# Attention on one core: probabilities transposed and multiplied one query tile later, in four slots

**Profiler page.** How to read it: one execution, slowest core, us unless ns; L and a number is a source line. 1 busy time by engine, 2 the same in 40 slices (tenths; PEclk the granted TensorE clock), 3 DMA queues, 4 the chain that set the end, 5 groups by cost and what they waited for, 6 DMA issues and landing times. The chain is left out here.

```text
span 2765.9 us, 36427 instructions
## 1 busy us (share of the span) xinstructions
PE 2611.4 (94%) x13264; PEld 2208.0 (80%) x13264; DVE 1158.5 (42%) x2233; ACT 853.3 (31%) x1575; POOL 419.6 (15%) x891
## 2 busy tenths in 40 slices
PE   7999999998998899899869899997989999999998
PEld 6888888887786887777757688886768888888887
DVE  4333333323321421577744576665433333333333
ACT  4322222222311422455433444442332211122112
POOL 3444444442000213100001011011000000000000
PEclk9999999999999899999989999999989999999999
DMA  4211111101521321121143201101433111121111
GB/s 154 69 60 47 59 47 53 53 25 51 183 107 60 108 77 63 54 58 55 47 132 120 73 24 47 55 27 43 157 116 112 47 45 46 45 61 45 38 53 68
DMA packets 72671, 192.57 MB, mean 70 GB/s; under 512 B 8000, under 2 KB 29440, under 8 KB 71680
## 3 DMA queue, kind: packets, MB, share of 16 engines
q1 hardware_dynamic: 72576, 191.31, 21.4%
HBM read 149.34 MB, written 37.75 MB: 68 GB/s over the span
## 5 line engine op out<-in xcount | busy, mean ns | idle before, releaser
L527 PE MATMUL ra_qkv_ps<-ra_wh,ra_xl 128*128 (+1 forms) x512 | 206.7, 404 | 3.7 <-DVE ra_wl L420 3.7
L2538 PE MATMUL ff_f_ps<-x_upper,ff_w1l 128*128 128x512 f32 x512 | 201.3, 393 | 7.2 <-DVE ff_w1l L2474 7.2
L2538 PE MATMUL ff_f_ps<-x_lower,ff_w1h 128*128 128x512 f32 x512 | 200.8, 392 | 0.0
L2538 PE MATMUL ff_f_ps<-x_upper,ff_w1h 128*128 128x512 f32 x512 | 200.7, 392 | 0.0
L527 PE MATMUL ra_qkv_ps<-ra_wh,ra_xh 128*128 (+1 forms) x512 | 200.5, 392 | 0.0
L527 PE MATMUL ra_qkv_ps<-ra_wl,ra_xh 128*128 (+1 forms) x512 | 199.9, 390 | 0.0
L2551 PE MATMUL ff_y_ps<-ff_w2h,ff_hl 128*128 128x512 f32 x512 | 199.2, 389 | 0.0
L2551 PE MATMUL ff_y_ps<-ff_w2l,ff_hh 128*128 128x512 f32 x512 | 199.2, 389 | 0.0
L2551 PE MATMUL ff_y_ps<-ff_w2h,ff_hh 128*128 128x512 f32 x512 | 199.2, 389 | 0.0
L2501 DVE TENSOR_TENSOR ff_acc<-ff_y_ps,ff_acc 128x1024 f32<-128x1024 f32 x64 | 78.4, 1225 | 213.9 <-PE ff_y_ps L2551 213.9
L527 PE MATMUL ra_gate_ps<-ra_wh,ra_xl 128*128 (+1 forms) x512 | 156.0, 305 | 0.0
(11 more groups left out here) (391 smaller groups left out, 6512.9 us busy)
## 6 DMA issues: line engine op xcount, KB each, us to landing
staging<-in_w_ff SPq DMA_DIRECT2D x64, 512.0 KB, 3.9
ra_raw<-in_w_in_a SPq DMA_DIRECT2D x32, 768.0 KB, 4.6
gated_a<-ra_sg SPq DMA_DIRECT2D x64, 128.0 KB, 1.9
staging<-in_w_out_a SPq DMA_DIRECT2D x16, 512.0 KB, 3.7
staging<-in_w_vr_c SPq DMA_DIRECT2D x16, 512.0 KB, 4.0
wa_gin<-gated_a SPq DMA_DIRECT2D x6, 1024.0 KB, 5.0
staging<-in_x SPq DMA_DIRECT2D x8, 512.0 KB, 3.9
wa_xin<-in_x SPq DMA_DIRECT2D x8, 512.0 KB, 4.9
```

The lines of the kernel that those rows point to most:

```text
L527: last = pe.matmul(out, a[:, kt, t * P:(t + 1) * P], b[:, ds(slot, 1), kt, at:at + n].rearrange("p a n -> p (a n)"), start=(kt == 0 and i ...
L2538: last = pe.matmul(f_ps[j % 2][:, :], a[:, kt, f * P:(f + 1) * P], b[:, kt, half * HALF:(half + 1) * HALF], start=(kt == 0 and i == 0), st ...
```

**Timings so far.**

| what | value |
|---|---|
| median of 3 executions | 2768.25 us (2767.34 to 2770.98) |
| the profiled execution's own time | 2767.77 us |
| its span in the trace | 2765.9 us |
| TensorE busy | 2611.4 us, 94% |
| VectorE busy | 1158.5 us, 42% |
| ScalarE busy | 853.3 us, 31% |
| heads of the attention, in the trace | about 1127 to 1400 us of the span |

**Computes.**

```python
def block(args):
    qn_i, qr_i, i = args
    sc = jnp.einsum('bqhd,bkhd->bhqk', qn_i, k_nope) + jnp.einsum('bqhr,bkr->bhqk', qr_i, k_rope)
    sc = sc.astype(jnp.float32) * scale
    ...
    sc = jnp.where(mask[None, None], sc, -jnp.inf)
    p = jax.nn.softmax(sc, axis=-1).astype(v.dtype)
    return jnp.einsum('bhqk,bkhd->bqhd', p, v)
...
o = mla_attention(q_nope, q_rope, k_nope, k_rope, v)
y = (jax.nn.silu(gate) * o) @ w_out
```

**Change tried.** The transposes of tile i - 2, in place of i - 1, stand behind the scores of tile i on all three engines, the product with the values moves from odd to even i, and VectorE scales tile i - 1, in place of i, right behind the maximum of tile i. The projections of the next head stand right behind the scores. ScalarE's exponential comes first in each step. Four probability slots, two of them in `staging`, take the place of two, and the exponential no longer waits for transposes. SyncE loads the next stage's weights into `staging` only when tile 5 of the last head has been transposed. The products and their sizes stay the same.

```diff
@@ -1371,6 +1371,11 @@
         vh, vl = (w[:, 4:8, :].rearrange("p (u a) (b n) -> p u (a b) n", u=2, n=P) for w in spare)
         prob = sb("prob", [P, 2, SEQ])
         sg = sb("sg", [P, 2, SEQ])
+
+        def prob_slot(i):
+
+            return staging[:, i % 4, :] if i % 4 < 2 else prob[:, i % 4 - 2, :]
+
         early = sb("early", [P, P], BF16)
         late = sb("late", [P, P // 2], BF16)
         nmax = sb("nmax", [P, 2])
@@ -1402,10 +1407,6 @@
         def last_group(h, i):
             return TG * h + groups(i)[-1][0]
 
-        def before(h, i, n):
-
-            return (h, i - n) if i >= n else (h - 1, i - n + NT)
-
         def projection(g):
 
             return ((2, 3, 4), (0, 1))[g // 2], ((cqh, cql), (kvh, kvl))[g // 2], g % 2
@@ -1467,6 +1468,7 @@
             sp.wait_ge(qrT_copied, NT)
             load_rotary(0, 0)
             heads(sp, head)
+            sp.wait_ge(T_mm, last_group(H - 1, 5) + 1)
             ahead(sp)
             store(H - 1, 1)
             for slot in range(2):
@@ -1506,32 +1508,28 @@
                     act.activation(pth[:, k0:k0 + nk, i % 2 * P:(i % 2 + 1) * P],
                                    T_ps[g % 2][:, 0:nk * P].rearrange("p (k n) -> p k n", n=P), ACT.Copy).then_inc(Th_done, 1)
 
-            def exponential(h, i, older):
+            def exponential(h, i):
                 act.wait_ge(max_done, NT * h + i + 1)
-                if older >= 2:
-                    act.wait_ge(T_mm, last_group(*before(h, i, 2)) + 1)
                 w = (i + 1) * P
-                act.activation(prob[:, i % 2, 0:w], s_ps[i % 2][:, :, :].rearrange("p a n -> p (a n)")[:, 0:w], ACT.Exp,
+                act.activation(prob_slot(i)[:, 0:w], s_ps[i % 2][:, :, :].rearrange("p a n -> p (a n)")[:, 0:w], ACT.Exp,
                                bias=nmax[:, i % 2:i % 2 + 1], accum_out=rsum[:, i % 2:i % 2 + 1]).then_inc(exp_done, 1)
 
             def head(h, u, first, behind):
                 for i in range(NT):
-                    if i:
-                        transposed_upper(h, i - 1)
-                    exponential(h, i, i if first else 2)
-                    if i == 0 and not first:
-                        transposed_upper(h - 1, NT - 1)
+                    exponential(h, i)
+                    if i < 4 and behind:
+                        project_upper(h + 1, 1 - u, i)
+                    if i >= 2:
+                        transposed_upper(h, i - 2)
+                    elif not first:
+                        transposed_upper(h - 1, i - 2 + NT)
                     if i == 0:
                         r_upper(h, 1)
                     if not behind:
                         continue
-                    if i < 4:
-                        project_upper(h + 1, 1 - u, i)
                     if i == 5:
                         r_upper(h + 1, 0)
                     if i == 6:
-                        if not first:
-                            act.wait_ge(v_mm, 4 * h)
                         v_upper(h + 1, 1 - u)
                     if i == 5 and behind > 1:
                         w_upper(h + 2)
@@ -1561,6 +1559,7 @@
             act.wait_ge(v_copied, NT)
             v_upper(0, 0)
             heads(act, head)
+            transposed_upper(H - 1, NT - 2)
             transposed_upper(H - 1, NT - 1)
 
         @block.gpsimd
@@ -1638,7 +1637,7 @@
                 dve.reciprocal(rinv[:, i % 2:i % 2 + 1], rsum[:, i % 2:i % 2 + 1]).then_inc(inv_done, 1)
                 dve.wait_ge(inv_done, n + 1)
                 w = (i + 1) * P
-                dve.tensor_scalar(prob[:, i % 2, 0:w], prob[:, i % 2, 0:w], rinv[:, i % 2:i % 2 + 1], None,
+                dve.tensor_scalar(prob_slot(i)[:, 0:w], prob_slot(i)[:, 0:w], rinv[:, i % 2:i % 2 + 1], None,
                                   ALU.mult).then_inc(prob_done, 1)
 
             def gate(h, j, slot):
@@ -1651,24 +1650,25 @@
 
             def head(h, u, first, behind):
                 for i in range(NT):
+                    maximum(h, i)
                     if i:
-                        maximum(h, i)
-                        if i >= 3 and i % 2:
-                            gate(h, (i - 3) // 2, u)
-                        if i == 1 and not first:
-                            gate(h - 1, 3, 1 - u)
-                        transposed_lower(h, i - 1)
-                    else:
-                        maximum(h, 0)
-                        if not first:
-                            transposed_lower(h - 1, NT - 1)
-                    normalise(h, i)
+                        normalise(h, i - 1)
+                    elif not first:
+                        normalise(h - 1, NT - 1)
+                    if i < 4 and behind:
+                        project_lower(h + 1, 1 - u, i)
+                    if i >= 4 and i % 2 == 0:
+                        gate(h, (i - 4) // 2, u)
+                    elif i % 2 == 0 and not first:
+                        gate(h - 1, 2 + i // 2, 1 - u)
+                    if i >= 2:
+                        transposed_lower(h, i - 2)
+                    elif not first:
+                        transposed_lower(h - 1, i - 2 + NT)
                     if i == 0:
                         r_lower(h, 1)
                     if not behind:
                         continue
-                    if i < 4:
-                        project_lower(h + 1, 1 - u, i)
                     if i == 5:
                         r_lower(h + 1, 0)
                     if i == 5 and behind > 1:
@@ -1683,6 +1683,9 @@
             w_lower(1)
             v_lower(0, 0)
             heads(dve, head)
+            normalise(H - 1, NT - 1)
+            gate(H - 1, 2, 1)
+            transposed_lower(H - 1, NT - 2)
             transposed_lower(H - 1, NT - 1)
             gate(H - 1, 3, 1)
 
@@ -1737,7 +1740,7 @@
                         pe.wait_ge(Tl_done, TG * h + g - 1)
                     for k in range(nk):
                         last = pe.transpose(T_ps[g % 2][:, k * P:(k + 1) * P],
-                                            prob[:, i % 2, (k0 + k) * P:(k0 + k + 1) * P], ident[:])
+                                            prob_slot(i)[:, (k0 + k) * P:(k0 + k + 1) * P], ident[:])
                     last.then_inc(T_mm, 1)
 
             def values(h, j, slot):
@@ -1756,18 +1759,16 @@
             def head(h, u, first, behind):
                 for i in range(NT):
                     scores(h, i, u, i if first else 2)
-                    if i == 0 and behind:
-                        project(h + 1, 0)
-                    if i == 0 and not first:
-                        transposes(h - 1, NT - 1, 2)
-                    if i == 1 and not first:
-                        values(h - 1, 3, 1 - u)
-                    if i >= 3 and i % 2:
-                        values(h, (i - 3) // 2, u)
-                    if i:
-                        transposes(h, i - 1, i - 1 if first else 2)
-                    if 0 < i < 4 and behind:
+                    if i < 4 and behind:
                         project(h + 1, i)
+                    if i >= 4 and i % 2 == 0:
+                        values(h, (i - 4) // 2, u)
+                    elif i % 2 == 0 and not first:
+                        values(h - 1, 2 + i // 2, 1 - u)
+                    if i >= 2:
+                        transposes(h, i - 2, i - 2 if first else 2)
+                    elif not first:
+                        transposes(h - 1, i - 2 + NT, 2)
 
             def rotary(t):
 
@@ -1806,6 +1807,8 @@
             pe.wait_ge(v_copied, NT)
             pe.wait_ge(qrT_copied, NT)
             heads(pe, head)
+            values(H - 1, 2, 1)
+            transposes(H - 1, NT - 2, 2)
             transposes(H - 1, NT - 1, 2)
             values(H - 1, 3, 1)
     return sems
```

**Predicted.** The prediction took TensorE to set the pace in the heads, losing time to waits for VectorE and ScalarE. From 2768.25 us it took 19.4 us of waits and 1.5 us of low clock: 2747 us, 8 times in 10 between 2739 and 2760.

**Effect.** The kernel needs nearly the same time, 0.48% more.

The changed kernel takes 2783.22 us (median of 5, 2779.37 to 2784.30) against 2767.34 us before (median of 5): a ratio of 1.0048, with a 95% interval of 1.0037 to 1.0059. (A ratio goes by all the runs and need not be that of the two medians, here 1.0057.) It is slower by 0.5%, where 0.8% faster was forecast.

A forecast was written before the change was run, and what follows sets the result against it.

The forecast's parts named there:

- The first step: In a middle head of 33.00 us, TensorE sets the pace with 29.65 us of matmuls and waits for VectorE and ScalarE.
- The second step: Ahead of the transposes, the wait for scaled probabilities nearly vanishes: of 10.6 us, 2 stay, at the last head's end.
- The third step: Ahead of the values, the wait for lower halves shrinks from 15.8 to about 5 us, with projections as filler.
- The term's size: TensorE's waits in the heads: 8.6 us saved ahead of transposes plus 10.8 us ahead of values, 19.4 us.
- The strongest way to the other side: In the heads, VectorE's in-order list becomes the limit; a net 1 us lost per head gives about 2776 us; slower: 0.05.
- The late load of the next stage's weights: Load into staging: the last products and the store still stand ahead of its use, so nothing is counted.
- The low clock behind the gap at the last head's start: Clock of 0.68, about 3 us for 10 us of time, may go with the gap; half counted, 1.5 us.

**Why the prediction was wrong.**

The main cause is the order on ScalarE. The change put the exponential of tile i ahead of the upper copy of earlier transposes. ScalarE works through its list in order, so a copy whose input lay ready stood behind an exponential that waited for a later maximum from VectorE, and the lower copy, the product with the values and the next transposes waited in turn. This move alone, made in the kernel before, cost 18 us (2787.85 against 2770.02 us, ratio 1.0073); with the copies ahead of the exponential again, the changed kernel turned from 0.5% slower to 0.3% faster (2760.55 us, ratio 0.9968 to before). ScalarE's wait for the maximum goes with it: 21.9 us before, 109.4 us with the change, 16.2 us with the copies ahead of the exponential again.

The traces say the same of the heads alone. Here is the time from the first scores to the first product of the next stage, one trace of each kernel:

| us | copies ahead of the exponential | exponential ahead of the copies |
|---|---|---|
| without the rest of the change | 286.0 (before) | 307.3 |
| with the rest of the change | 278.7 | 300.5 (the change) |

ScalarE's order cost 21.3 us without the rest of the change and 21.8 us with it, and the rest won 7.3 and 6.8 us. The change is a small gain and a larger loss in one. In the kernel of 278.7 us the projection's copy stands ahead of the exponential as well, and what that part is worth is not shown.

- The first step was that TensorE sets the pace in the heads and loses time to waits for the other two. It held: of the 14.5 us that the heads lost from the first scores to the last product with the values, 12 us are idle time of TensorE (30.1 before, 42.0 with the change), while VectorE and ScalarE had 191.5 and 132.4 us of work in 289 us.
- The second step was that the lag would take nearly all of the 10.6 us of waiting for scaled probabilities. It held fully: no such wait is left, where 2 us had been kept.
- The third step failed: the wait ahead of the values was to shrink from 15.8 to 5 us, because projections stand as filler in front of two of the four products. It went to 29.2 us. The forecast asked what TensorE has to do between transposes and values, and had no term for the copies between them. It didn't ask what stands ahead of the upper copy in ScalarE's list. The diff showed it: the call of the exponential moved ahead of the copy, and it waits for the maximum of a tile two later. One row of the timeline has it: transposes end at 1302.16 us, the copy, which takes 0.86 us for both parts, starts at 1305.26.
- The same omission left out a wait of 10.3 us that had not been there: transposes that need a buffer free of earlier transposes, whose lower copy is late.
- The term's size was off too. Even with ScalarE's order put right, the rest of the change won 9.5 us (2770.02 - 2760.55), not 19.4: the values still waited 14.4 us and the transposes 8.6 us. One place of the trace points to VectorE's list, where maximum, scaling and gate run back to back for about 2 us ahead of a lower copy whose input is ready; VectorE itself waited only 7.8 us for upper copies there. No run with ScalarE's order put right moved an entry of that list, so this is argued and not shown.
- The strongest way to the other side was named as VectorE's in-order list becoming the limit, at about 2776 us. That it lies near the measured 2783.22 us is chance, as the engine is the wrong one: VectorE was idle more, not less (97.5 us in the heads, 79.8 before), and putting its scaling behind the lower copy made the kernel slower still (2794.31 us), since the scaling then waited behind the late copies. The reading of its list was off as well: the gate stood ahead of a lower copy before the change too, and the scaling is what is new there.
- The late load of the next stage's weights was counted as nothing, and was nothing: TensorE's gap ahead of the next stage is 11.52 us before and 11.51 us after.
- The low clock behind the gap at the last head's start was to go in half the cases, for 1.5 us. It didn't. Taking 1 minus the granted clock times the length of the stretch, it cost 3.2 us before (clock 0.68, 1365 to 1375 us) and 3.4 us with the change (0.83, 1370 to 1390 us, behind a wait of 3.71 us). Over all the heads, in stretches of 10 us, the same estimate gives about 8 us before, 12 with the change and 9 with ScalarE's order put right, idle time included. So by this estimate the clock doesn't stand behind the gain, and it stands behind less than 4 of the 14.5 us lost.
- The rows with ScalarE's order put right show what stood ahead of the lower clock. Behind a wait of 3.20 us at the last head's start the granted clock was 0.50 from 1355 to 1360 us, the lower of the two levels of 1.2 and 2.4 GHz, and the first product with the values (1355.73 us) took 0.58 us. Behind a wait of 1.24 us it was 1.00 from 1365 to 1375 us, and that product (1365.46 us) took 0.38 us. The Trainium skill, TensorE: Matmul & The Clock Gate, section "HAM oscillation — how this bites in real kernels", tells of a kernel in which long waits of TensorE bring the slower clock back for the matmuls behind them; these two rows agree.

The Trainium skill, Perfetto Trace Analysis, section "Optimization Strategy", advises to take the gaps of the engine that should be full, find the semaphore that each waits on, and ask how the work behind it could start sooner. This case agrees, and here one step back wasn't enough: the gap's row names VectorE's lower copy, 29.2 us, and the cause is seen only on the engine behind that one, in ScalarE's wait for the maximum, 109.4 us.

The 3.0 us by which the changed kernel reached the heads later aren't explained. The changed kernel with ScalarE's order put right had 2.9 us of them too (1130.0 us), and the kernel before with the exponential moved ahead had none (1127.0 us), so they don't belong to the main cause. With VectorE's scaling moved in the changed kernel they were 7.9 us (1135.0 us). They don't arise at one place either: 2.1 us of the changed kernel's are there after the first 95 us of the program, where the kernel with ScalarE's order put right has lost none. There is one trace of each kernel, so it stays open whether they belong to the kernels or to the executions.

**What to carry to other kernels.**

When work is moved to a later step, write down the list of every engine in its new order, and for each entry the latest event that it waits for: an entry that waits for something new must not stand ahead of one whose input is old. The share of time that an engine is busy didn't show this; ScalarE was busy for about half of these stretches, and the order of its list still cost 18 us. A change made of several moves is best split before it is judged: here the lag with its four slots goes with a gain of 9.5 us once the copies stand ahead of the exponential (2760.55 against 2770.02 us). With the exponential ahead of them, the kernels with and without it took 2783.22 and 2787.85 us, which the intervals of the two ratios (1.0037 to 1.0059 and 1.0048 to 1.0099) don't tell apart.

**What the runs showed that was not expected.**

VectorE's scaling, moved behind the lower copy in the changed kernel, took the time from 2783.22 to 2794.31 us though it adds no work; the trace puts 8.5 us of this in the heads. A place in an in-order list cost more here than the forecast's way to a slower kernel had allowed for: that took a net loss of 1 us a head, and ScalarE's order alone cost 18 us over 8 heads, 2.2 us a head.
